# Prompt attention with a second, transposed set of scores

## The diff under test

For each head the kernel after makes the scores twice. The first set, with queries on partitions, serves the maximum alone. VectorE writes the negated maxima as four diagonal matrices (`neg_max`), and a product of a matrix of ones with them adds each query's negated maximum to the second set, which has keys on partitions. ScalarE's exponent of the second set goes straight to `pT`. The values product has `pT` as the weights and 128 columns, 64 of values and 64 of ones, so that its result (queries on partitions) has the row sums beside the outputs; VectorE divides, and per pair of heads TensorE transposes the result. The heads are staggered: in the stretch of items of head h stand the first scores of head h, the second scores of head h-1 and the values of head h-2, 40 places for 32 items.

```diff
+            def scores(h, i):
+                s, q = QT * h + i, QT - 1 - i
...
+                if s >= 2:
+                    pe.wait_ge(max_done, s - 1)
...
+            def scores_T(h, j):
+                s = QT * h + j
+                if j == 0:
+                    pe.wait_ge(diag_ok, h + 1)
+                if s >= 2:
+                    pe.wait_ge(exp_done, s - 1)
+                n, out = S - P * j, ps[:, 2 + s % 2, :]
+                pe.matmul(out[:, 0:n], kT[0:HD + 2, h, NS + P * j:NS + P * j + P], qT[0:HD + 2, h, NS + P * j:T],
+                          start=True, stop=False, skip_group_check=True)
+                pe.matmul(out[:, 0:P], mask_b[:, :], ident_b[:, :], start=False, stop=False, skip_group_check=True)
+                pe.matmul(out[:, 0:n], ones_r[:, :], neg_max[:, h % 2, :, :].rearrange("p q c -> p (q c)")[:, P * j:S],
+                          start=False, stop=True, skip_group_check=True).then_inc(st_done, 1)
...
-                if m == 6 * TT - 3:
-                    scores(0)
-            def turn_probs(s):
-                pe.wait_ge(p_ready, s + 1)
...
-                for j in range(s % QT + 1):
-                    mm = pe.transpose(ps[:, 3 + s % 2, P * j:P * j + P], prob[:, s % 2, P * j:P * j + P], ident[:, :])
-                mm.then_inc(pT_done, 1)
             def values(h):
-                for j in range(QT):
-                    mm = pe.matmul(ps[half:half + HD, 5, P * j:S],
-                                   v_nat[:, 1 + j, HD * h:HD * h + HD],
-                                   pT[h % 2][:, S * j:S * j + S - P * j],
...
+                for q in range(QT):
+                    for j in range(q + 1):
+                        c0 = S * j + P * (q - j)
+                        mm = pe.matmul(ps[:, 4, P * q:P * q + P], pT[h % 2][:, c0:c0 + P], value_window(j, h),
+                                       start=(j == 0), stop=(j == q), skip_group_check=True)
                 mm.then_inc(pv_done, 1)
+            def turn_pair(p2):
+                pe.wait_ge(norm_done, 2 * p2 + 2)
...
+                for q in range(QT):
+                    mm = pe.transpose(ps[:, 5, P * q:P * q + P], att_nat[:, q, :], ident[:, :])
+                mm.then_inc(oT_done, 1)
...
+            for s in range(QT * (H + 2)):
+                h, i = s // QT, s % QT
+                if h < H:
+                    scores(h, i)
+                if i == 0 and h >= 2:
+                    values(h - 2)
+                if 1 <= h <= H:
+                    scores_T(h - 1, i)
+                if i == QT - 1 and h >= 2 and h % 2 == 1:
+                    turn_pair((h - 2) // 2)
...
+            def exponent(h, j):
...
+                act.wait_ge(st_done, s + 1)
+                act.activation(pT[h % 2][:, S * j:S * j + n], ps[:, 2 + s % 2, 0:n], ACT.Exp).then_inc(exp_done, 1)
...
-                if m == 6 * TT - 1:
-                    exponent(0)
...
-            def copy_probs(s):
...
-            def share(s):
...
+            def spread_max(h):
+                dve.wait_ge(max_done, QT * (h + 1))
...
+                dve.tensor_tensor(neg_max[:, h % 2, :, :],
+                                  ident[:, :].rearrange("p (a c) -> p a c", a=1).broadcast_to([P, QT, P]),
+                                  soft[:, 3 + h % 2, :].rearrange("p (q a) -> p q a", a=1).broadcast_to([P, QT, P]),
+                                  ALU.mult).then_inc(diag_ok, 1)
+            def normalise(h):
+                dve.wait_ge(pv_done, h + 1)
...
+                out = ps[:, 4, :].rearrange("p (q c) -> p q c", q=QT)
+                link(dve.reciprocal(ri[:, :].rearrange("p (q a) -> p q a", a=1), out[:, :, HD:HD + 1]))
+                dve.tensor_tensor(att_nat[:, :, HD * (h % 2):HD * (h % 2) + HD], out[:, :, 0:HD],
+                                  ri[:, :].rearrange("p (q a) -> p q a", a=1).broadcast_to([P, QT, HD]), ALU.mult)\
+                   .then_inc(norm_done, 1)
...
+            for s in range(QT * (H + 2)):
+                h, i = s // QT, s % QT
+                if h < H:
+                    maximum(h, i)
+                    if i == QT - 1:
+                        spread_max(h)
+                if i == 1 and h >= 2:
+                    normalise(h - 2)
...
```

More of the change, by code:

```diff
@@ L168, in build @@
         n_small = sb("n_small", [P, 6, 4], F32)
-        soft = sb("soft", [P, 4, 4], F32)
+        soft = sb("soft", [P, 5, 4], F32)
+        ones_r = sb("ones_r", [P, P], F32R)
         glu_new = sb("glu_new", [P, CT, NS], F32)
@@ L190, in build @@
         sq = at("sq", [P, 2, T], F32, zone_sq + TB)
-        prob = at("prob", [P, 2, S], F32, zone_sq)
+        neg_max = at("neg_max", [P, 2, QT, P], F32R, zone_sq)
         prob_s = at("prob_s", [P, 2, KS], F32, zone_sq)
@@ L204, in build @@
         kT = sb("kT", [P, H, T], F32)
-        v_nat = sb("v_nat", [P, TT, H * HD], F32)
+        v_all = sb("v_all", [P, TT * H * HD + HD], F32)
+        v_nat = v_all[:, 0:TT * H * HD].rearrange("p (t c) -> p t c", t=TT)
         zone_glu = where[0]
@@ L237, in build @@
         p_sT = at("p_sT", [P, 2, 3, P], F32, zone_nb)
+        att_nat = at("att_nat", [P, QT, P], F32, zone_nb)
         glu_nat = at("glu_nat", [NS, 2, DA], F32, zone_pt)
@@ L271, in glu_window, with value_window @@
             return bass.AP(rows_.tensor, rows_.offset, [list(rows_.ap[0]), [HIST + NQ, NB], [1, NQ], [1, TAPS]])
+        def value_window(j, h):
+            rows_ = v_all[:, :]
+            at_ = (1 + j) * H * HD + HD * h
+            return bass.AP(rows_.tensor, rows_.offset + at_, [list(rows_.ap[0]), [TT * H * HD - at_, 2], [1, HD]])
         def two(ap):
@@ L296, in build @@
         glu_nT, glu_nat_ok = sem("glu_nT"), sem("glu_nat_ok")
-        s_done, max_done, exp_done, p_ready, pT_done, pT_evac = (sem("s_done"), sem("max_done"), sem("exp_done"),
-                                                                sem("p_ready"), sem("pT_done"), sem("pT_evac"))
+        s_done, max_done, diag_ok, st_done, exp_done = (sem("s_done"), sem("max_done"), sem("diag_ok"),
+                                                        sem("st_done"), sem("exp_done"))
+        norm_done, oT_done = sem("norm_done"), sem("oT_done")
         pv_done, mh_done, ml_done = sem("pv_done"), sem("mh_done"), sem("ml_done")
@@ L420, in _ @@
                     for j in range(4):
-                        sp.wait_ge(s_done, QT * (2 * j + 2))
+                        sp.wait_ge(st_done, QT * (2 * j + 2))
                         gather(i["cache_v"], v_pg[j], j, vpg_in[j])
@@ L507, in _ @@
             link(pool.tensor_tensor(head_is[:, :], heads[:, 0, :], heads[:, 1, :], ALU.add))
+            link(pool.memset(ones_r[:, :].bitcast(F32), 1.0))
+            link(pool.memset(v_all[:, TT * H * HD:], 1.0))
             pool.memset(f_aug[:, :, :, :], 1.0).then_inc(consts, 1)
@@ L818, in turn_glu @@
                 mm.then_inc(glu_nT, 1)
-            def scores(s):
-                h, q = s // QT, s % QT
+            def scores(h, i):
+                s, q = QT * h + i, QT - 1 - i
                 if s == 0:
                     pe.wait_ge(aug_evac, 4 * TT)
[L825 to L828, removed]
+                if s < 2:
+                    pe.wait_ge(nat_evac, 6 * TT - 1 + s)
+                if s >= 2:
+                    pe.wait_ge(max_done, s - 1)
                 n = P * (q + 1)
-                pe.matmul(ps[:, (s + 2) % 3, 0:n], qT[0:HD + 2, h, NS + P * q:NS + P * q + P], kT[0:HD + 2, h, NS:NS + n],
+                pe.matmul(ps[:, s % 2, 0:n], qT[0:HD + 2, h, NS + P * q:NS + P * q + P], kT[0:HD + 2, h, NS:NS + n],
                           start=True, stop=False, skip_group_check=True)
-                pe.matmul(ps[:, (s + 2) % 3, P * q:n], ident_b[:, :], mask_b[:, :], start=False, stop=True,
+                pe.matmul(ps[:, s % 2, P * q:n], ident_b[:, :], mask_b[:, :], start=False, stop=True,
                           skip_group_check=True).then_inc(s_done, 1)
+            def scores_T(h, j):
[10 more added lines that the diff above has]
+                          start=False, stop=True, skip_group_check=True).then_inc(st_done, 1)
             pe.wait_ge(evac_done, ordinal(6))
@@ L857, in _ @@
                     turn_heads(m - 2)
-                if m == 6 * TT - 3:
-                    scores(0)
-            def turn_probs(s):
-                pe.wait_ge(p_ready, s + 1)
-                if s >= 2:
-                    pe.wait_ge(pT_evac, s - 1)
-                for j in range(s % QT + 1):
-                    mm = pe.transpose(ps[:, 3 + s % 2, P * j:P * j + P], prob[:, s % 2, P * j:P * j + P], ident[:, :])
-                mm.then_inc(pT_done, 1)
-            def values(h):
[L870 to L873, removed]
-                for j in range(QT):
-                    mm = pe.matmul(ps[half:half + HD, 5, P * j:S],
-                                   v_nat[:, 1 + j, HD * h:HD * h + HD],
-                                   pT[h % 2][:, S * j:S * j + S - P * j],
```

(75 more changed lines are left out.)

## The computation

```python
def fox_attend(q, k, v, f_q, f_k, q_pos, k_pos):
    s = jnp.einsum('nqhd,nkhd->nhqk', q, k).astype(jnp.float32) * ATTN_SCALE
    s = s + jnp.swapaxes(f_q, 1, 2)[:, :, :, None] - jnp.swapaxes(f_k, 1, 2)[:, :, None, :]
    mask = k_pos[None, :] <= q_pos[:, None]
    s = jnp.where(mask, s, -jnp.inf)
    p = jax.nn.softmax(s, axis=-1)
    return jnp.einsum('nhqk,nkhd->nqhd', p.astype(v.dtype), v)
```

## Baseline

| what | before |
|---|---|
| median of three runs | 1339.64 us |
| the profiled execution, its span | 1336.5 us |
| PE busy | 1275.2 us (95%) |
| DVE busy | 639.7 us (48%) |
| ACT busy | 459.8 us (34%) |
| POOL busy | 226.4 us (17%) |
| chain that ended last, by engine | PE 79%, DVE 7%, POOL 2%, ACT 1% |

### One profiled run, no edit

The page is one execution under the profiler, slowest core; times in us unless marked ns, Lnnn a source line. Parts: engine busy times, 40 slices in busy tenths (PEclk is TensorE's granted clock), DMA queues, the critical chain, the costliest instruction groups (busy, mean ns, idle before and its releaser), DMA issues.

```text
span 1336.5 us, 22887 instructions
## 1 busy us (share of the span) xinstructions
PE 1275.2 (95%) x9658; PEld 1208.1 (90%) x9658; DVE 639.7 (48%) x835; ACT 459.8 (34%) x725; POOL 226.4 (17%) x230
## 2 busy tenths in 40 slices
PE   6998886789999999999999999989999999999998
PEld 5998883345999999999999999989999999999998
DVE  5586699754454334334243444763533343432431
ACT  5624434444243223123133432733431231321321
POOL 3048887320120000000000221132000000000000
PEclk9999996789999999999999999999999999999999
DMA  5331220223133222222222222112222222222311
GB/s 151 99 108 36 89 87 34 67 75 95 64 104 116 67 94 95 95 79 78 94 95 95 69 90 95 64 37 95 95 91 69 95 95 95 75 82 94 96 64 67
DMA packets 111754, 113.17 MB, mean 85 GB/s; under 512 B 6414, under 2 KB 105882, under 8 KB 111663
## 3 DMA queue, kind: packets, MB, share of 16 engines
q1 hardware_dynamic: 110111, 107.50, 25.1%
q0 software_dynamic: 1472, 4.44, 1.1%
q10 hardware_dynamic: 88, 0.02, 0.0%
HBM read 107.21 MB, written 5.16 MB: 84 GB/s over the span
## 4 chain that ended last, share of the span: by engine, by line
PE 79%; DVE 7%; POOL 2%; ACT 1%; issue 1%; ACTq 0%; DVEq 0%
PE ps L684 72%; DVE c_f L1541 3%; PE ps L875 2%; PE ps L940 1%; DVE prob L1638 1%; POOL nat_buf L583 1%; PE ps L914 1%; PE ps L968 1%; PE ps L830 1%; POOL A_lo L659 1%; DVE a_f L1855 1%; PE ps L866 1%; DVE soft L1630 0%; POOL nat_buf L590 0%; DVE w_lo L1458 0%
## 5 line engine op out<-in xcount | busy, mean ns | idle before, releaser
L684 PE MATMUL ps<-A_hi,w_hi 128*128 128x272 f32 x1408 | 294.3, 290 | 7.7 <-DVE xT L1484 4.1
L684 PE MATMUL ps<-A_lo,w_hi 128*128 128x272 f32 x1408 | 292.3, 289 | 0.0
L684 PE MATMUL ps<-A_hi,w_lo 128*128 128x272 f32 x1408 | 291.6, 289 | 0.0
L1123 ACT ACTIVATE w_hi<-w_raw 128x1024 fp32r<-128x1024 f32 x180 | 189.0, 1050 | 264.4 <-DVE xT L1752 249.3
L684 PE MATMUL ps<-B_hi,w_hi 128*128 128x272 f32 x1280 | 265.9, 289 | 0.0
L684 PE MATMUL ps<-B_lo,w_hi 128*128 128x272 f32 x1280 | 264.9, 288 | 0.0
L684 PE MATMUL ps<-B_hi,w_lo 128*128 128x272 f32 x1280 | 263.9, 288 | 0.0
L684 PEld LDWEIGHTS ps<-A_hi,w_hi 128*128 128x128 f32 x1408 | 222.4, 189 | 10.2 <-ACT xT L1153 4.5
L1458 DVE TENSOR_TENSOR w_lo<-w_raw,w_hi 128x1024 fp32r<-128x1024 f32 x180 | 221.7, 1231 | 4.4 <-ACT w_hi L1123 4.4
L684 PEld LDWEIGHTS ps<-A_hi,w_lo 128*128 128x128 f32 x1408 | 222.5, 190 | 0.0
L684 PEld LDWEIGHTS ps<-A_lo,w_hi 128*128 128x128 f32 x1408 | 221.1, 190 | 0.0
(11 more groups left out here) (276 smaller groups left out, 1152.6 us busy)
## 6 DMA issues: line engine op xcount, KB each, us to landing
w_raw<-in_w_ff_up SPq DMA_DIRECT2D x64, 512.0 KB, 4.5
w_raw<-in_w_ff_down SPq DMA_DIRECT2D x64, 512.0 KB, 4.3
w_raw<-in_w_in_ab SPq DMA_DIRECT2D x20, 512.0 KB, 4.8
w_raw<-in_w_in_c SPq DMA_DIRECT2D x16, 512.0 KB, 4.0
w_raw<-in_w_out_ab SPq DMA_DIRECT2D x8, 512.0 KB, 4.6
k_pg<-in_cache_k SPq DMA_DIRECT2D x16, 256.0 KB, 3.5
v_pg<-in_cache_v SPq DMA_DIRECT2D x16, 256.0 KB, 3.6
w_raw<-in_w_out_c SPq DMA_DIRECT2D x8, 512.0 KB, 4.0
```

The source lines that it names most:

```text
L684: mm = pe.matmul(ps[:, 2 * s + half, 0:HALF], wt[:, j % 4, k, :], mv[:, k, half * HALF:(half + 1) * HALF], start=(k == 0 and at_ == 0), st ...
L1123: act.activation(w_hi[:, j % 4], w_raw[:, b % 2, :, P * (j % 2):P * (j % 2) + P], ACT.Copy)\
```

## Measured

Change in run time: +0.51%.

The kernel became slower by half a per cent: 1346.39 us as the median of four runs (1343.33 to 1350.66) against 1340.18 us for the kernel before in the same runs, a ratio of 1.0051 (95% interval 1.0035 to 1.0067). The profiled executions differ by 5.1 us, 1341.6 against 1336.5 us.

What follows compares the result with a forecast made beforehand. No engine full; a ring per score tile bounds the attention. Sixteen items at VectorE's 2.2 us reach 240, sixteen at TensorE's 2.2 plus 9 us tail 284, plus 3, 4 and 1: 292 instead of 296.7, so 1335 us (1326 to 1344).

Steps and rivals of the forecast that it cites:

- 3 us of waiting for the layer norm's sums: Attention, added to the 284 us end: 3 us because the layer norm's sums now come earlier in the order.
- the expected gain: Attention stretch from 204 us: it would end at 292 instead of 296.7 us, about 4.6 us less.
- The pace of the first 16 items: Attention, 204.5 to 240 us: VectorE sets the pace with maximum, tap and new work, about 2.2 us an item.
- 4 us for TensorE's half clock: Start of the attention: 4 us added to the 284 us end, for a clock of 0.50 up to 222 us.
- strongest way to the other side: Third and fourth head: TensorE, short of work, stays at half clock; 12 us more, about 1347 us; slower overall 0.24.
- the ring of waits per score tile: Attention, 204 to 297 us: maximum, exponent, reciprocal, multiply, transposes, copy hold the stretch; the change takes it apart.
- forecast 8.7: TensorE's work per attention head at the undivided clock: from about 7.4 to about 8.7 us, 10 us more over eight heads.
- The row of eight transposes in 1.02 us: TensorE price in the attention: a float32 transpose taken as 1.02 / 4 = 0.26 us, ten transposes a head 2.6 us.
- the forecast 58: VectorE's busy time in the attention stretch, 204 to 297 us: 69 becomes about 58 us.
- the prediction's own prices: VectorE, attention: 32 multiplies (about 20 us) and 32 reciprocals leave; eight diagonal products, eight normalisations of some 0.6 us each enter.

## Review

### Why the prediction was wrong

The prediction was 1335 us, 4.6 us less than before, and the kernel after took 1346.4 us, 6.2 us more. Two terms of its sum failed, one on each side of the attention's end; a third came out by luck.

**The main cause lies outside the attention, and the prediction did not consider it at all.** It took the time behind the attention as fixed, a cost of nothing for which it gave no reason. But the change makes TensorE's program 306 instructions longer ahead of a feed-forward loop whose body is 1,578 instructions, and so moves the loop in the instruction memory. At the loop's jump back at 577 us TensorE then stood 3.10 and 1.30 us with nothing released to wait for, ran at the half clock until 587 us, and ten more instruction packets of 16.4 KB were fetched (74 against 64), seven of them from 570 to 635 us, where the kernel before fetched none. This jump cost 6.8 us: from it to the end of the next eight tiles TensorE took 54.95 us, against 48.11 us in the kernel before. With the attention ending 0.5 us earlier and 1.3 us won later in a stage whose clock stayed at 1.00, that is all of the 5.1 us between the two traces. Beginning the loops at the first slot of a fetch block, with the attention left as it is, brought the changed kernel from 1346.4 to 1338.44 us (0.9988 of before); beginning them at slot 224 in the kernel before, with no change of the attention, took that one to 1349.62 us (1.0076), while slot 0 left it at 1338.42 us. So the placement both takes the loss away and makes it. One part stays open: three of eight executions of the changed kernel took 1348.8 to 1350.7 us, and the two that were traced, at 1343.3 and 1344.2 us, show one such jump each; what lies in the 5 us between them no trace shows.

The Trainium skill's page "Runtime: NRT & Kernel Launch", section "Instruction fetch mechanics", says that instructions are refilled in 16 KiB blocks of 256, and in a note that a taken branch to a place outside a window of two blocks must wait for its fetch. The packets of 16.4 KB and the wait at the jump agree. By the window of two blocks, though, each jump here would wait, since the body is over six blocks long; the kernel before jumps back with the next product 0.25 us later, so here the measurement decides against the note. The same section puts TensorE's memory at 128 KiB, or 2,048 instructions, which is eight blocks. From slot 0 the 1,578 instructions touch seven blocks, from slot 224 eight. That eight are one too many fits both measurements, but by the page's size they would still fit, so why they wait stays open; only slots 0 and 224 were placed, and the exact slot of the unplaced loops was not measured.

**"3 us of waiting for the layer norm's sums" was too small by some 7 us.** The mechanism was right: TensorE reached the product of the sums at 261.27 - 5.6 = 255.7 us, VectorE's last tap ended only at 256.05 us, and GpSimd then needed 1.34 + 2.20 + 1.34 us. What was missed is that the idle time is paid twice. TensorE stood 5.6 us and then ran at a granted clock of 0.69 from 261 to 275 us, where a head's values took 3.35 instead of 2.29 us. By the clock the slow stretch cost an estimated 14 x 0.31 = 4.3 us, so 9.9 us with the wait; moving the two sums two and three places later took 9.6 us off, 1338.44 to 1328.88 us. This ate the whole of the expected gain: with the loops placed alike the change is worth nothing, 1338.44 against 1338.42 us, and with the sums moved as well it is worth 9.5 us.

**The pace of the first 16 items came out by luck.** The prediction let VectorE set it, at 2.2 us an item, up to 240 us, and added 4 us for TensorE's half clock apart from that. The fourth head's stretch ended at 241.2 us, but from 211.5 us on TensorE set the pace: it was busy 29.4 of 29.5 us up to 241 us, first at the half clock, and VectorE 24.1 us. The number came close because the prediction had 2.2 us an item for TensorE too, and because the cost of the half clock, which it added on top, lies within this time. For the same reason its strongest way to the other side did not happen: it had TensorE short of work and at the half clock into the third and fourth head, but TensorE was not short of work, and its clock was 0.84 from 222 to 232 us and 1.00 from 232 to 245 us. That this way's 1347 us lies near the measured time is chance.

What held: the ring of waits per score tile came apart, as the wait before the transposes (19.5 us) against that before the values (1.1 us) shows; the half clock at the start was there, 0.50 up to 222 us; and where TensorE had neither the wait nor the half clock, a stretch of one head took 8.1 to 8.8 us (forecast 8.7).

Two readings were wrong without much harm. The row of eight transposes in 1.02 us was taken for four: a transpose shows as one instruction, not two (80 of them for the 80 transposes of eight heads), so it costs 0.13 us, and by these prices a head grew from an estimated 6.1 to 8.1 us of TensorE's work, 16 us over eight heads and not 10. The sum went by the work after the change, 8.7 us a head, so it hardly suffered. And VectorE's work fell from 68.9 to 58.9 us, near the forecast 58, but the prediction's own prices give about 55 us (69 less 20 for the multiplies and 4.8 for the reciprocals, plus 9.6 and some 1.4 for what comes in); the diagonal products cost 1.03 us each and not 0.6.

### What to carry to other kernels

A change that lengthens an engine's program also moves every loop behind it; where a body is many instruction packets long (six here), compare the traces at each jump back and the count of instruction packets before the changed lines are blamed, and place the loop's head explicitly when variants are compared. When a stage is made faster or its order is shortened, look for work that other engines do on a fixed schedule beside it: a wait that was hidden becomes the longest one. An idle time of TensorE can cost itself and a slow clock behind it, here 5.6 us of waiting for 9.6 us in all.

### What the runs showed of the hardware

- A jump back of TensorE over 1,578 instructions cost nothing in one placement (0.25 us between products, as inside the body) and 5.4 to 7.2 us in others: 3.1 to 3.7 us of standing, up to 1.5 us more some products later, and some microseconds at the half clock.
- The chain of waits names a split of weights on VectorE for 1.2 us of that stand (578.63 to 579.86 us). That the place of TensorE's loop alone took the whole stand away shows that the split was not its cause. "Issue" on an engine that has no reason to wait was here the sign of missing instructions.
- Between traces of kernels that differ only in the placement of later loops, the start of the output projection, which ends the attention, varied by over two microseconds: 335.5 us in the kernel after, 338.0 us with its loops at slot 0, and 336.0, 335.6 and 338.1 us in the three of the kernel before. A difference of that size in one pair of traces is not yet a finding; the jump's cost is, because it is read within one stage and was seen again in a second trace of the same kernel (6.8 and 7.2 us).
